# Router logits by column quarters and a fold, with the weighing of values split in two

### What is the reference?

```python
o = jnp.einsum('bnkgqs,bnskd->bnqkgd', p.astype(vb.dtype), vb)      # weighing of values
...
x = _layer_norm(ALPHA * x + (1.0 + g1) * y, ln_mix_g[l], ln_mix_b[l])
h = x * (1.0 + sc2) + sh2
...
scores = jax.nn.sigmoid(jnp.einsum('td,de->te', h, router_w,        # (2048, 1024) x (1024, 32)
                                   preferred_element_type=jnp.float32))
```

### What does the change do?

The logits of a tile are no longer summed over all eight chunks in one place with h2T stationary. The router's weights (128 x 32) are stationary, chunk k goes to column quarter k mod 4 of the array, and four partial sums of 32 experts x 128 tokens stand one above the other in 128 rows of PSUM. ScalarE copies them to SBUF, and one product with a constant 0/1 matrix folds the four and turns the result to tokens x experts. The weighing of values is issued in two parts: blocks 0 and 1 before positions and quarters, block 2 (where a tile has three) after the quarters and before the fold; its end is signalled after block 2. ScalarE's copy of the parts stands between its copies of h2T and its cast into yb.

```diff
+                  ("fold", E)):
+    put("fold", p[:, None] % E == np.arange(E)[None, :])
+        logit_parts = sb("logit_parts", [P, P])
...
-            def weigh(t):
-                pe.wait_ge(pT_ready, 2 * QPAIRS * (t + 1))
-                if t > 0:
-                    pe.wait_ge(yb_low, t)
+            def weigh(t, chunks):
                 n = len(blocks_of_tile(t))
-                for c, b in enumerate(blocks_of_tile(t)):
+                if 0 in chunks:
+                    pe.wait_ge(pT_ready, 2 * QPAIRS * (t + 1))
+                    if t > 0:
+                        pe.wait_ge(yb_low, t)
+                for c, b in list(enumerate(blocks_of_tile(t)))[chunks.start:chunks.stop]:
                     for g in range(KV_HEADS):
                         rows = slice(HD * g, HD * g + HD)
                         last = mm(O[rows, :], v_all[:, b, rows],
                                   pT[:, g, c, :, :].rearrange("p a b -> p (a b)"), start=(c == 0), stop=(c == n - 1))
-                last.then_inc(o_filled, 1)
+                if chunks.stop >= n:
+                    last.then_inc(o_filled, 1)
...
-            def logits(t):
+            def logit_quarters(t):
                 pe.wait_ge(h2T_ready, 2 * t + 2)
...
                 for k in range(DC):
-                    last = mm(M[:, 0:E], h2T[:, k, :], rw[:, k, :], start=(k == 0), stop=(k == DC - 1))
-                last.then_inc(logits_filled, 1)
+                    quarter = slice(E * (k % 4), E * (k % 4 + 1))
+                    last = mm(M[quarter, 2 * P:3 * P], rw[:, k, :], h2T[:, k, :], start=(k < 4), stop=(k >= 4))
+                last.then_inc(parts_filled, 1)
+
+            def fold_logits(t):
+                pe.wait_ge(parts_ready, t + 1)
+                mm(M[:, 0:E], logit_parts[:, :], C["fold"], start=True, stop=True).then_inc(logits_filled, 1)
...
                 if attn is not None:
-                    weigh(attn)
+                    weigh(attn, range(0, 2))
                 if (u := pair_at(s, 6)) is not None:
                     positions(u)
                 if route_of is not None:
-                    logits(route_of)
+                    logit_quarters(route_of)
+                if attn is not None and len(blocks_of_tile(attn)) > 2:
+                    weigh(attn, range(2, 3))
+                if route_of is not None:
+                    fold_logits(route_of)
...
                         if route_of > 0:
-                            act.wait_ge(logits_filled, route_of)
+                            act.wait_ge(parts_filled, route_of)
                         nc.scalar.copy(h2T[:, 4 * part:4 * part + 4, :], T[part][:, :].rearrange(
                             "p (a b) -> p a b", a=4)).then_inc(h2T_ready, 1)
+                    act.wait_ge(parts_filled, route_of + 1)
+                    if route_of > 0:
+                        act.wait_ge(logits_filled, route_of)
+                    nc.scalar.copy(logit_parts[:, :], M[:, 2 * P:3 * P]).then_inc(parts_ready, 1)
```

More of the change, by code:

```diff
@@ L70 @@
                   ("group_tie", GROUPS * GROUPS), ("e_plus_1", E), ("e_from_32", E), ("tile_starts", TILES - 1),
-                  ("minus_half", 1), ("masked", 1), ("alternating", E), ("eps", 1), ("token_tiles", TILES)):
+                  ("minus_half", 1), ("masked", 1), ("alternating", E), ("eps", 1), ("token_tiles", TILES),
+                  ("fold", E)):
     CONST[_name] = (_at, _at + _n)
@@ L1066, in attend_tokens @@
             sem("h2T_filled"), sem("h2T_ready"), sem("logits_filled"), sem("sc_ready"))
+        parts_filled, parts_ready = sem("logit_parts_filled"), sem("logit_parts_ready")
         x1_steps, x1_stored, h2_stored = sem("x1_steps"), sem("x1_stored"), sem("h2_stored")
```

### Where does the old version spend its time?

One profiled execution on the slowest core, in us unless ns is written; L12 is line 12 of the kernel. 1 busy time (PEld: TensorE's weight loads), 2 busy tenths in 40 slices (PEclk: granted clock), 3 DMA queues, 4 the chain that ended last, 5 costly groups with the idle time before them and its releaser, 6 DMA issues. The chain is left out here.

```text
span 1898.6 us, 28284 instructions
## 1 busy us (share of the span) xinstructions
PE 1664.0 (88%) x8080; PEld 1319.7 (70%) x8081; DVE 1318.2 (69%) x1985; ACT 963.2 (51%) x1508; POOL 308.7 (16%) x312
## 2 busy tenths in 40 slices
PE   3999879983799999998289999999999999999950
PEld 2767558862467777776168888888888888888840
DVE  5578768974367777776575989778665866665938
ACT  2213362223567777662253767556444745544727
POOL 0000100000000111111221242222121231211213
PEclk9999889996799999998589999999999999999985
DMA  7657663226633233321488798998696896785657
GB/s 292 232 186 267 224 228 104 80 82 230 242 110 104 95 103 104 111 90 67 195 339 287 267 395 301 350 326 295 219 331 195 265 381 203 256 288 172 209 150 315
DMA packets 116419, 412.30 MB, mean 217 GB/s; under 512 B 11857, under 2 KB 47953, under 8 KB 87684
## 3 DMA queue, kind: packets, MB, share of 16 engines
q1 hardware_dynamic: 95604, 342.08, 47.3%
q0 software_dynamic: 19744, 68.20, 14.1%
q10 hardware_dynamic: 1008, 1.22, 0.2%
HBM read 332.76 MB, written 80.81 MB: 218 GB/s over the span
## 5 line engine op out<-in xcount | busy, mean ns | idle before, releaser
L1912 ACT CAST gate_up_hi<-gate_up_raw 128x1024 fp32r (+1 forms) x256 | 266.1, 1054 | 101.1 <-PE psum_up L1853 64.4
L2055 DVE TENSOR_TENSOR gate_up_lo<-gate_up_raw,gate_up_hi 128x1024 fp32r<-128x1024 f32 x256 | 300.6, 1221 | 15.0 <-ACT gate_up_hi L1912 4.4
L466 PE MATMUL proj_bank<-x_hi,w_hi 128*128 128x512 f32 x448 | 182.7, 408 | 21.9 <-DVE w_lo L578 15.6
L467 PE MATMUL proj_bank<-x_lo,w_hi 128*128 128x512 f32 x448 | 178.1, 398 | 0.0
L468 PE MATMUL proj_bank<-x_hi,w_lo 128*128 128x512 f32 x448 | 177.9, 397 | 0.0
L1848 PE MATMUL psum_gate<-gate_up_hi,x_hi 128*128 128x512 f32 x392 | 158.5, 404 | 9.9 <-DVE x_lo L2055 5.7
L1862 PE MATMUL psum_y<-down_hi,h_hi 128*128 128x512 f32 x392 | 158.3, 404 | 4.7 <-DVE h_lo L2055 4.7
L2055 DVE TENSOR_TENSOR down_lo<-down_raw,down_hi 128x1024 fp32r<-128x1024 f32 x128 | 150.8, 1221 | 8.5 <-ACT down_hi L1920 5.2
L644 DVE SCALAR_TENSOR_TENSOR conv<-y_win,cw,conv 128x1008 f32<-128x1008 f32 (+1 forms) x120 | 154.0, 1283 | 3.0
L1851 PE MATMUL psum_up<-gate_up_lo,x_hi 128*128 128x512 f32 x392 | 154.1, 393 | 0.0
L1850 PE MATMUL psum_up<-gate_up_hi,x_hi 128*128 128x512 f32 x392 | 153.9, 393 | 0.0
(11 more groups left out here) (279 smaller groups left out, 3420.0 us busy)
## 6 DMA issues: line engine op xcount, KB each, us to landing
gate_up_raw<-in_w_gate_up SPq DMA_DIRECT2D x128, 1024.0 KB
down_raw<-in_w_down SPq DMA_DIRECT2D x64, 1024.0 KB, 6.3
x_raw<-in_ada_w SPq DMA_DIRECT2D x16, 1024.0 KB, 4.8
w_raw<-in_w_in SPq DMA_DIRECT2D x28, 512.0 KB, 5.6
x_raw<-in_xT SPq DMA_DIRECT2D x16, 512.0 KB, 7.8
q_kept<-q_stage SPq DMA_DIRECT2D x32, 256.0 KB, 2.8
q_tile<-q_kept SPq DMA_DIRECT2D x16, 512.0 KB, 4.1
wo<-w_out_kept SPq DMA_DIRECT2D x8, 1024.0 KB, 15.7
```

Source lines behind the costliest of these rows:

```text
L466: mm(bank[:, :], w_hi[side][:, k, :], x_hi[m][:, k, :], start=(k == 0), stop=False)
L467: mm(bank[:, :], w_hi[side][:, k, :], x_lo[m][:, k, :], start=False, stop=False)
L1912: nc.scalar.copy(gu_hi[:, k, :], raw_chunk(slot, k)).then_inc(gu_high_ready, 1)
L2055: return tt(out, raw, high.bitcast(F32), ALU.subtract)
```

### How fast was the old version?

| quantity | value |
|---|---|
| median time | 1898.95 us |
| time of the profiled execution | 1900.98 us |
| its span | 1898.6 us |
| TensorE matmul busy | 1664.0 us (88%) |
| VectorE busy | 1318.2 us (69%) |
| ScalarE busy | 963.2 us (51%) |
| granted TensorE clock, mean of the span | 0.933 |
| 540 to 905 us: TensorE / VectorE / ScalarE busy | 342.98 / 256.65 / 233.88 us |
| logits (L1241), sixteen passes a step | 543.9 to 901.0 us |

### What did the forecast say?

It took a TensorE-ScalarE loop to hold each attention step, with the cast starting later: +5.6 us without positions, +4.5 with, about 2 back in the last steps, sum +8, 1907 us; 8 in 10 between 1901 and 1913.

### What happened to the run time?

Change in run time: +0.57%.

The changed kernel takes 1909.85 us (median of four runs, 1908.08 to 1912.03) against 1899.32 us for the kernel before (median of four). The ratio is 1.0057 with a 95% interval of 1.0039 to 1.0074: slower by 7 to 14 us. The profiled execution's span is 1906.5 us, its mean granted clock 0.94.

The account below looks back on a forecast made before the run.

Parts of the forecast that it names:

- What bounds the stage: Attention stage, some 25 us a step: TensorE's weighing, ScalarE's chain to the pT copy (TensorE idle 1.50 us), then TensorE full.
- The old logits cost nothing where they stood: Attention steps: the old logits, 1.97 us, follow the weighing and run under ScalarE's chain, costing nothing.
- The narrow products' size: Sixteen narrow router passes in the attention stage: 0.7 us estimated with quartered weight load and overlapping column groups, from 1.97 us.
- The eight steps: Attention steps without positions: each lengthens by 0.7 us because ScalarE's cast starts later, +5.6 us in all.
- Steps with positions: Five attention steps: ScalarE comes 1.9 us later, less about 1.0 us of TensorE slack; +0.9 us each, +4.5 in all.
- The last steps: Attention steps without new scores, at the stage's end: bound by TensorE, they give back about 2 us.
- The other side: Five steps, slow clock gone and TensorE holding: each wins 1 to 2 us, about 1892 us; faster by over 0.2%: 0.12.

### Why was the prediction right?

The main cause of the 10.5 us: the change puts the quarters, and in every second step the positions as well, ahead of ScalarE's cast of the attended values (yb), and that cast starts the chain that paces the stage. The cast came 0.72 us later in steps without positions and 1.96 us later in steps with them, and those steps grew by 0.72 and 1.11 us. With the same quarters, copy and fold, but behind the cast, the kernel took 1897.39 us, a ratio of 0.9999 (0.9989 to 1.0008) to the kernel before. With the old logits and only the weighing split around them it took 1933.7 us (1.0193). Undoing the split alone doesn't help: with the weighing whole and first, but ScalarE's copy of the partial sums still ahead of its cast, the kernel took 1912.47 us (1.0079), since the copy waits for the quarters and the cast stands behind it.

Point by point:

- **What bounds the stage.** Said: a loop of TensorE's weighing, ScalarE's chain to the copy of pT, and TensorE's full stretch from there on. Held. From the cast to TensorE's second group of probability transposes, which waits for that copy, it is 8.18 us in a step without positions before, and in both kinds of step after. With the split alone a cast 2.05 us later made the step 2.06 us longer.
- **The old logits cost nothing where they stood.** Held in the steps without positions: with the quarters, copy and fold behind the cast these took 25.21 us, not less than the 25.05 before. In the steps with positions it was only half true, since there TensorE came 0.97 us late for the copy: the same kernel took 25.29 us for them instead of 25.99. TensorE's work was said to fall by about 1 us a step; it fell by 0.64 in a step without positions (about 1.2 off the logits, 0.16 back for the cut weighing and 0.4 for the fold), and appeared as idle.
- **The narrow products' size.** Said 0.7 us by an estimate for the sixteen passes; they take 0.57 us, and the cut weighing another 0.16 (1.87 and 1.01 us in two parts against 2.72 in one, start to next start), which the prediction left out. That 0.7 was the delay of the cast all the same is in part luck. The eight steps gave 8 x 0.72 = 5.8 us where 5.6 were said. The Trainium skill, page "TensorEngine Tiling (Array Packing)", section "When to Use Tiling", names this swap of operands with four column tiles for an output 32 wide, and its overview puts the speedup at up to 4x. The trace agrees: 0.57 us where the old form took 1.80 us from its start to the next product (798.18 to 799.98 in the timeline before), 3.2 times less. The same page's section "PSUM Bottleneck" warns that the copy out of PSUM may become the limit after such a speedup; here the copy takes only 0.27 us, and what it can cost comes from its place: with the weighing whole, that place kept the cast at 4.57 us behind the transposes of h2 instead of 3.81.
- **Steps with positions.** Said +0.9 us each from 1.9 us of delay less 1.0 us of slack; measured 1.96 us of delay, 0.97 us of slack, and +1.11 (the last 0.12 lies behind the copy of pT), so 5.6 us where 4.5 were said. With the positions moved behind the fold the first three of these steps took 25.87 us instead of 27.10.
- **The last steps.** This is the term that was most mis-sized: 2 us were to come back there, 0.5 did (60.66 to 60.14 us). In the first step without new scores TensorE does finish its projection a microsecond sooner, but ScalarE's cast waits for the parts, 4.94 us behind the transposes instead of 2.95, VectorE gets the sigmoid later, and it was VectorE that the next norm waited for: the last tile's h2 came 0.87 us later still. Only the last logits, at the lower clock, came quicker, by 1.4 us. The prediction took these steps to be TensorE's without showing a row of them. With the quarters, copy and fold behind the cast these steps took 58.72 us, 1.9 less than before: the 2 us are there once nothing holds the cast. Together: 5.8 + 5.6 - 0.5 = 10.9 us, against the +8 that were said; 1909.85 us lies in the range, in its upper half.
- **The other side.** Said: if TensorE held the steps with positions, the end of the slow clock would win 1 to 2 us in each. The slow stretch did go, from a clock of 0.93 to 1.00 over such a step, and it won nothing in the changed kernel, since ScalarE held them. With the quarters behind the cast it won 0.70 us in each (25.29 us instead of 25.99), so the thought was sound and its size too large. The kernel with the weighing whole shows the same from the other end: a step with five microseconds at 0.66 ahead of the copy of pT was not longer than one at 1.00.

What stays open is why some steps of equal make meet a slow stretch behind the copy of pT and others don't. By an estimate, the kernel with quarters, copy and fold behind the cast would come out some 4 us under the kernel before without them (three steps of about 1.6 us, less the 0.6 us by which its stage is longer); no run here shows it.

### What carries over to other kernels?

Before work on an engine is moved or made faster, find the instruction on which the next engine of the loop waits, and count only what comes to stand ahead of it: here 0.64 us less TensorE work in a step was worth nothing, and 0.72 us more ahead of that instruction cost 0.72. An engine with a fixed order passes delay on through a copy placed early as well as through the data itself, so a small new copy belongs behind the long chain that the next step needs, not ahead of it. Look at the steps where the pipeline drains separately: another engine may hold them.

### What did the hardware show that was not expected?

- What a slow stretch of the clock costs depends on where it falls. In the kernel before it fell ahead of the copy of pT in the steps with positions (0.58 over 4 us) and cost about 1 us. With the weighing whole, five microseconds at 0.66 ahead of the copy cost nothing (25.80 against 25.77 us). In the kernel with quarters, copy and fold behind the cast, stretches behind the copy of pT cost 1.6 us each (26.79 against 25.21 us).
- With the short logits the slow stretches of the main steps were gone in the changed kernel (mean clock of 1.00 in the steps read; 0.99 against 0.97 before, from the h2 transposes of step 3 to the last). But they are there in each of the three other kernels with the same short logits: 0.66 over five microseconds with the weighing whole, 0.58 and 0.56 with the positions last, and three steps with the quarters, copy and fold behind the cast, where other steps with the same idle times of TensorE (1.1 and 1.5 us) had none. So it isn't shown that the shorter logits took them away. The Trainium skill, page "TensorE: Matmul & The Clock Gate", Part 1, says that the clock is gated by recent activity and has the two levels 1.2 and 2.4 GHz. The windows here agree as far as the levels go (0.50 in a whole stretch of the kernel with the split alone), and no run here shows what picks the steps.
- Sixteen passes in column quarters follow each other every 36 ns (0.57 us), where the sixteen of the old form took 113 ns each (1.80 us) with a quarter of the moving columns. Whether that comes from the overlap of the quarters or from the smaller load of weights (110 ns recorded instead of 192), no run separates.
